# First blocks in two parts of the width, and five pieces of the last output unit ahead of the last mask

## The chip, the cores and the metric

The kernel runs on all 8 cores of one Trainium2 chip, two dies of four cores. Each core computes its own share of the tokens and reads everything else that it needs; the cores do not talk to each other. The metric is the device time of the slowest core, in microseconds.

## What is computed

One decoder layer over x (2048 tokens, width 1024). One projection gives eight groups of 512 columns; four feed a gated short convolution, four a stick-breaking attention of 8 heads of 64. An output projection, a residual and a layer norm close the layer.

```python
proj = jnp.einsum('bsd,de->bse', h_res, w_in[layer])
b_c, c_c, h_c, z_c, q, k, v, z_a = jnp.split(proj, 8, axis=-1)
conv_out = jax.nn.silu(z_c) * _short_conv(b_c, c_c, h_c, conv_w[layer])
attn_out = jax.nn.silu(z_a) * _stick_breaking_attention(q, k, v)
mix = jnp.concatenate([conv_out, attn_out], axis=-1)
sub = jnp.einsum('bse,ed->bsd', mix, w_out[layer])
h_res = _layer_norm(DEEPNORM_ALPHA * h_res + sub, ln_gain[layer], ln_bias[layer])
```

In the attention the weight of key s for query t is the sigmoid of their score times the product of (1 - sigmoid) over all keys between them, for s before t only; so a block of keys needs the sum of softplus over all later blocks, and the blocks are walked from the last one down.

## The kernel before

**Tiling.** The tokens are 16 blocks of 128; each core owns 16 tokens of every block as queries (256 in all), and computes keys and values of all blocks itself. The width of 1024 is 8 chunks of 128 (DCH), over which every projection is summed. Each fp32 operand is split in two fp16 halves, a high one by ScalarE (ACT, `split_high`, L949) and a low one by VectorE (DVE, `split_low`, L1112), which also signals that the operand may be used (`split_done`). Each product is then three: high by high, high by low, low by high.

**The first blocks.** Value units of blocks 15, 14, 13, 12 and key units of the four head pairs of the same tile (FIRST, 8 units in 8 PSUM banks) are computed first. Their twelve operands are x15, x14, x13, x12 (the blocks of x), V0 to V3 and K0 to K3 (128 columns each of the value and key weights). PARTS cuts the 8 chunks of each into parts: SP's queue (L658) loads part 0 of all twelve, then part 1 of all, then part 2, in the order x15, V0, V1, x14, V2, V3, x13, x12, K0 to K3. After ten warm-up products (L880) TensorE goes through the parts in the same way. Within a part `first_values` and `first_keys` issue, in this order: block 15 with V0 and V1 (256 columns), block 14 with the same, block 15 with V2 and V3, block 14 with the same, block 13 and block 12 with all four (512 columns), then K0 to K3 (512 columns). Ahead of each group stands a wait on `split_done` for the newest operand. Three products per chunk belong to a group. The value groups write PSUM tiles named arg (L781), the key groups sums, o_acc and proj (L791). The conversions of ACT and DVE follow the order of the loads, one per load. A first unit is taken from its bank by ACT and DVE once its last part is done.

**The rest.** 24 steps follow, each with a block of keys: the mask product with a triangle (`sums_within`, L843), sums over the block (L833), the values of the step before (`values`, L872), the scores of the step after next (L821). Between them stand pieces (eighths) of the remaining projection units (`unit_piece`, L771), dealt out to the steps by FILL. The last three units are a value unit and the two output units ("o", 0) and ("o", 1), each 18 products of 512 columns. `fill_steps` gives all eight pieces of ("o", 1) to the last step (23), and then moves the first LAST_AHEAD of them to the end of step 22, which puts them in front of the mask product of step 23. After it on TensorE come the other pieces, `values(22)`, 18 products of the second row tile (L920), `values(23)`, which waits for the low half of step 23's weights (ACT L1016 and L1025, then POOL L1370), and the rest of the output.

Of the kernel before, what the change touches and what calls it, by code (L numbers as in the profile page):

```python
# [32 lines left out]
DCH = D_MODEL // PART  # L33
# [92 lines left out]

LAST_AHEAD = 3


def fill_steps():

    steps, u0 = [[] for _ in range(NS)], NPRE
    for units, first, last in FILL:
# [4 lines left out]
        u0 += len(units)  # L140
    steps[LAST_STEP - 1] += steps[LAST_STEP][:LAST_AHEAD]
    del steps[LAST_STEP][:LAST_AHEAD]
    return steps
# [80 lines left out]
ATTN_PART = PART_OF_CHUNK[CHUNKS]  # L224
LAST_CHUNKS = list(range(CHUNKS + HP, 2 * CHUNKS))
FIRST_BLOCKS = range(NTB - SUB, NTB)
PARTS = [slice(0, 2), slice(2, 5), slice(5, DCH)]


def x_loads(blk):  # L230
    return [("x", blk, part) for part in range(len(PARTS))] if blk in FIRST_BLOCKS else [("x", blk, None)]


def w_loads(group, chunk):
    return [("w", group, chunk, part) for part in range(len(PARTS))] if group in (G_V, G_K) else \
        [("w", group, chunk, None)]


def needs_of(unit):
# [11 lines left out]
    if kind == "v":  # L251
# [3 lines left out]
        needs = [(part.start * PIECES // (2 * DCH), [load for group in together for load in group[i:i + 1]])  # L255
                 for i, part in enumerate(PARTS)]
        return needs + [(PIECES // 2 + part.start * PIECES // (2 * DCH), x_loads(top - 1)[i:i + 1])
                        for i, part in enumerate(PARTS)]
    if kind == "za":
# [122 lines left out]
def plan_ring():  # L382
# [4 lines left out]
    for i, load in enumerate(LOADS + [None] * (ROWS + 2)):  # L387
# [6 lines left out]
        tenants[slot].append((i, whole))  # L394
        early_part = whole != i and load[-1] < len(PARTS) - 1
        counts[slot] += not early_part
# [25 lines left out]
def layer_program(nc, x_own_rows, x_own, x_blocks, w_blocks, conv_taps_in, future_in, w_out, ln_gain, ln_bias, out):  # L422
    with ExitStack() as ctx:
# [135 lines left out]
        def chunks_of(load):  # L559

            return slice(0, DCH) if load[-1] is None else PARTS[load[-1]]

# [903 lines left out]
```

## Time and profile before

| | |
|---|---|
| time, median of 2 runs | 334.32 us (321.54 and 347.1) |
| the profiled execution's own time | 321.45 us |
| its span, slowest core (core 4) | 319.7 us |
| spans of the eight cores | 317.4 to 319.7 us |
| TensorE busy | 310.3 us, 97% of the span |
| VectorE, ScalarE, GpSimd busy | 214.8, 190.7, 51.0 us |
| DMA | 34.19 MB, mean 107 GB/s |

The span runs from the first to the last instruction of a core. A row of a timeline gives the start, the duration, the engine, the line of the kernel, the operation, what it writes and reads, and in brackets how long the engine stood idle ahead of it and which instruction ended that. PE is TensorE, PEld its load of weights. Where the time between the starts of two products is shorter than the duration of one, they are pipelined; then the distance of the starts tells the rate.

### The profile page before, as it was taken

Reading aid. Unit: us, or ns where it says so; the run is one execution under the profiler, and the core shown is the slowest. Engines: PE = TensorE matmul, PEld = TensorE weight load, DVE = VectorE, ACT = ScalarE, POOL = GpSimd, SP = SyncE. Lnnn points to the kernel's source line nnn. Section 1 sums busy time; section 2 is a strip of 40 time slices with the busy share of each in tenths; the row PEclk is TensorE's granted clock in tenths of the full one; section 3 lists DMA queues with packets and bytes.
Section 4 is the critical chain, followed back from the end, with each engine's and each line's share of the span. In section 5 each row is a group of like instructions: output and inputs, shape, how many; then the busy total and the mean of one; then the engine's idle time right before and its main releaser. Section 6 shows DMA issues by size and latency. Waiting matters only on the chain.

```text
span 319.7 us, 7268 instructions; the slowest of 8 cores (317.4 to 319.7 us)
## 1 busy us (share of the span) xinstructions
PE 310.3 (97%) x3118; PEld 199.4 (62%) x3118; DVE 214.8 (67%) x351; ACT 190.7 (60%) x270; POOL 51.0 (16%) x47
## 2 busy tenths in 40 slices
PE   7999999999999999999999999999999999999990
PEld 2564647745667566558884687557867587774440
DVE  2566596567837566546359293939988979889076
ACT  4566575365645555655466389838586767777220
POOL 2000000000101110202110110223531114242202
PEclk9999999999999999999999999999999999999998
DMA  5899990155500131042142140031223321201103
GB/s 136 257 248 286 331 327 16 68 199 199 178 21 10 60 131 68 2 131 95 41 133 71 65 129 5 21 114 38 95 72 127 134 69 66 68 2 68 66 0 132
DMA packets 13568, 34.19 MB, mean 107 GB/s; under 512 B 1760, under 2 KB 6368, under 8 KB 13536
## 3 DMA queue, kind: packets, MB, share of 16 engines
q1 hardware_dynamic: 13536, 33.73, 32.7%
q8 instruction: 24, 0.39, 0.5%
q14 instruction: 8, 0.07, 0.1%
HBM read 32.68 MB, written 1.05 MB: 105 GB/s over the span
## 4 chain that ended last, share of the span: by engine, by line
PE 90%; DVE 7%; DMA 1%; issue 0%; DVEq 0%; ACT 0%; SPq 0%
PE proj L771 60%; PE arg L781 7%; PE arg L843 4%; PE arg L821 4%; PE o_acc L872 4%; PE proj L791 3%; PE arg L920 2%; PE sums L833 2%; PE o_acc L791 2%; PE sums L791 2%; DMA raw<-in_w_blocks_dram 1%; DVE sp_lo L1160 1%; DVE sp L1185 1%; DVE stats L1310 1%; DVE raw L1306 1%; DVE w_lo L1112 1%
## 5 line engine op out<-in xcount | busy, mean ns | idle before, releaser
L1370 POOL TENSOR_TENSOR wt_lo<-wt,wt_hi 128x640 f16<-128x640 f32 (+11 forms) x24 | 37.5, 1562 | 234.5 <-ACT wt_hi L1025 234.5
L771 PE MATMUL proj<-xo_hi,w_hi 128*128 128x256 f16 (+1 forms) x192 | 53.3, 278 | 0.0
L771 PE MATMUL proj<-xo_hi,w_lo 128*128 128x256 f16 (+1 forms) x192 | 53.2, 277 | 0.0
L771 PE MATMUL proj<-xo_lo,w_hi 128*128 128x256 f16 (+1 forms) x192 | 53.2, 277 | 0.0
L771 PE MATMUL proj<-w_hi,xt_hi 128*128 128x256 f16 (+1 forms) x160 | 47.1, 295 | 0.0
L771 PE MATMUL proj<-w_lo,xt_hi 128*128 128x256 f16 (+1 forms) x160 | 47.1, 294 | 0.0
L771 PE MATMUL proj<-w_hi,xt_lo 128*128 128x256 f16 (+1 forms) x160 | 47.1, 294 | 0.0
L1185 DVE SCALAR_TENSOR_TENSOR sp<-sums,sp 1x160 f32<-1x160 f32 (+10 forms) x84 | 27.6, 328 | 28.2 <-PE sums L833 27.2
L1007 ACT ACTIVATE sp_hi<-sp 128x512 f16<-128x512 f32 (+11 forms) x25 | 19.5, 782 | 37.2 <-DVE sp L1185 36.1
L771 PE MATMUL proj<-xt_hi,w_hi 128*128 128x512 f16 x96 | 36.5, 380 | 0.0
L771 PE MATMUL proj<-xt_lo,w_hi 128*128 128x512 f16 x96 | 36.4, 379 | 0.0
L771 PE MATMUL proj<-xt_hi,w_lo 128*128 128x512 f16 x96 | 36.4, 379 | 0.0
L1112 DVE SCALAR_TENSOR_TENSOR w_lo<-raw,w_hi 128x1024 f16<-128x1024 f32 (+2 forms) x31 | 33.3, 1099 | 2.1 <-ACT w_hi L949 2.1
L1016 ACT ACTIVATE wt<-arg,p_bias 128x640 f32<-128x640 f32 (+11 forms) x24 | 20.7, 861 | 17.5 <-PE arg L843 17.5
L949 ACT ACTIVATE w_hi<-raw 128x1024 f16<-128x1024 f32 (+2 forms) x31 | 28.2, 934 | 1.9 <-DMA raw<-in_w_blocks_dram 1.9
L1153 DVE SCALAR_TENSOR_TENSOR sp<-arg,sp 128x512 f32<-128x512 f32 (+11 forms) x25 | 21.9, 879 | 4.4 <-ACT sp L998 3.9
L1160 DVE TENSOR_TENSOR sp_lo<-sp,sp_hi 128x512 f16<-128x512 f32 (+11 forms) x25 | 23.2, 933 | 0.3
L1145 DVE TENSOR_SCALAR sp<-arg 128x512 f32<-128x512 f32 (+11 forms) x25 | 22.0, 882 | 0.8
L1122 DVE SCALAR_TENSOR_TENSOR k_all<-proj,k_all 128x512 f16<-128x512 f32 x14 | 9.6, 688 | 18.3 <-ACT k_all L962 18.1
L771 PEld LDWEIGHTS proj<-xo_hi,w_hi 128*128 128x128 f16 x192 | 18.7, 98 | 4.8 <-issue 0.9
L994 ACT ACTIVATE sp<-sp 128x512 f32<-128x512 f32 (+11 forms) x25 | 19.2, 771 | 3.5 <-DVE sp L1145 3.5
L771 PEld LDWEIGHTS proj<-xo_lo,w_hi 128*128 128x128 f16 x192 | 18.8, 98 | 3.3
(148 smaller groups left out, 584.5 us busy)
## 6 DMA issues: line engine op xcount, KB each, us to landing
raw<-in_w_blocks_dram SPq DMA_DIRECT2D x20, 512.0 KB, 4.6
raw<-in_x_blocks_dram SPq DMA_DIRECT2D x8, 512.0 KB, 5.0
raw<-in_w_out_dram SPq DMA_DIRECT2D x8, 512.0 KB, 3.9
k_all<-in_w_blocks_dram SPq DMA_DIRECT2D x8, 192.0 KB, 7.0
raw<-in_x_own_dram SPq DMA_DIRECT2D x4, 288.0 KB, 8.2
k_all<-in_w_blocks_dram SPq DMA_DIRECT2D x2, 512.0 KB, 9.8
v_all<-in_w_blocks_dram SPq DMA_DIRECT2D x2, 512.0 KB, 11.5
k_all<-in_x_blocks_dram SPq DMA_DIRECT2D x2, 512.0 KB, 13.5
```

The costliest lines, as they stand in the source:

```text
L771: last = mm(unit_banks[bank(u)][:, cols], lhs, rhs, start=start, stop=stop, skip_group_check=True)
L781: last = mm(unit_banks[bank(u)][:, cols], lhs, rhs, start=start, stop=stop, skip_group_check=True)
L791: last = mm(unit_banks[bank(u)][:, cols], lhs, rhs, start=start, stop=stop, skip_group_check=True)
L949: nc.scalar.activation(split_place(i)[0], raw_view(i), ACT.Copy, scale=split_scale(i))\
L1007: nc.scalar.activation(seen(sp_hi[:, n % 2, :], n)[:, heads, :], seen(sp[:, n % 2, :], n)[:, heads, :], ACT.Copy).then_inc(sph_done, 1)
L1016: nc.scalar.activation(seen(wt[:, :], n), seen(arg[n % 2][:, :], n), ACT.Exp, bias=p_bias[:, :], scale=1.0 / ROOT).then_inc(wt_done, 1)
L1112: stt(out=lo, in0=raw_view(i), scalar=split_scale(i), in1=hi, op0=ALU.mult, op1=ALU.subtract)\
L1145: nc.vector.tensor_scalar(seen(sp[:, n % 2, :], n)[:, heads, :], seen(arg[n % 2][:, :], n)[:, heads, :], 1.0 / ROOT, EXP_CLAMP, ALU.mult, ...
L1153: stt(out=e, in0=seen(arg[n % 2][:, :], n)[:, heads, :], scalar=1.0 / ROOT, in1=e, op0=ALU.mult, op1=ALU.max).then_inc(sp_done, 1)
L1160: nc.vector.tensor_tensor(*(seen(t[:, n % 2, :], n)[:, heads, :] for t in (sp_lo, sp, sp_hi)), ALU.subtract).then_inc(spl_done, 1)
L1185: last = stt(out=at, in0=sums_of(n - 1, slice(row, row + 1), half), scalar=CARRY_MAX, in1=at, op0=ALU.min, op1=ALU.add)
L1370: nc.gpsimd.tensor_tensor(seen(wt_lo[:, n % 2, :], n), seen(wt[:, :], n), seen(wt_hi[:, n % 2, :], n), ALU.subtract).then_inc(wtl_done, 1)
```

## The change

Two numbers. The 8 chunks of the first blocks' operands are cut into parts of three and five chunks instead of two, three and three; and LAST_AHEAD is five instead of three.

```diff
-LAST_AHEAD = 3
+LAST_AHEAD = 5
...
-PARTS = [slice(0, 2), slice(2, 5), slice(5, DCH)]
+PARTS = [slice(0, 3), slice(3, DCH)]
```

On SP's queue, at its start, the rows of before are these (raw, k_all and v_all are the buffers that take the raw operands; 128x256 is two chunks, 128 KB; the weights of V0 and V1 are the second row, V2 and V3 the fourth):

```order
L658 DMA raw<-in_x_blocks_dram 128x256
L658 DMA raw<-in_w_blocks_dram 128x256 x2
L658 DMA raw<-in_x_blocks_dram 128x256
L658 DMA k_all<-in_w_blocks_dram 128x256 x2
L658 DMA v_all<-in_x_blocks_dram 128x256 x2
L658 DMA k_all<-in_w_blocks_dram 128x256 x2
L658 DMA v_all<-in_w_blocks_dram 128x256 x2
L658 DMA raw<-in_x_blocks_dram 128x384
```

and of the changed kernel these:

```order
L658 DMA raw<-in_x_blocks_dram 128x384
L658 DMA raw<-in_w_blocks_dram 128x384 x2
L658 DMA raw<-in_x_blocks_dram 128x384
L658 DMA k_all<-in_w_blocks_dram 128x384 x2
L658 DMA v_all<-in_x_blocks_dram 128x384 x2
L658 DMA k_all<-in_w_blocks_dram 128x384 x2
L658 DMA v_all<-in_w_blocks_dram 128x384 x2
L658 DMA raw<-in_x_blocks_dram 128x640
```

The first twelve loads have three chunks (192 KB) each, and twelve loads of five chunks (320 KB) follow, 24 in place of 36. ACT's and DVE's conversions change in the same way, and on TensorE each group has nine products in the first part and fifteen in the second.

On TensorE, around the mask product of the last step (L843), with + for the changed kernel and - for the one before:

```order
 L771 MATMUL proj<-w_hi,v_all 128x512 x2
 L771 MATMUL proj<-w_lo,v_all 128x512
-L771 MATMUL proj<-w_hi,v_all 128x512
+L771 MATMUL proj<-w_hi,v_all 128x512 x2
+L771 MATMUL proj<-w_lo,v_all 128x512
+L771 MATMUL proj<-w_hi,v_all 128x512 x2
+L771 MATMUL proj<-w_lo,v_all 128x512
 L843 MATMUL arg<-sp_hi,tri 128x512 x2
 L843 MATMUL arg<-sp_lo,tri 128x512 x2
```

Five products of the unit ("o", 1) now stand ahead of L843 that stood behind it.

## Rows read from the trace of the kernel before

**Rows 1.** The page's part 4, the chain that ended last by engine.
```profile
PE 90%; DVE 7%; DMA 1%; issue 0%; DVEq 0%; ACT 0%; SPq 0%
```

**Rows 2.** The view of waits, TensorE, core 4; us in total, times, longest.
```profile
PE o_acc L880 <- POOL wt_hi L1357: 1.4, 1, 1.4
PE arg L781 <- DVE w_lo L1112: 0.7, 1, 0.7
PE arg L843 <- DVE sp_lo L1160: 0.2, 1, 0.2
```

**Rows 3.** The view of cores; span and granted clock.
```profile
core 1: 318.4 us, clock 0.993
...
core 4: 319.7 us, clock 0.997
```

**Rows 4.** The timeline of TensorE, core 4; start us, us, instruction.
```profile
6.53 0.39 PE L781 MATMUL arg<-w_hi,xt_hi 128*128 128x256 f16 x1 [0.69 <-DVE w_lo L1112]
6.71 0.42 PE L781 MATMUL arg<-w_lo,xt_hi 128*128 128x256 f16 x1
...
10.44 0.27 PE L781 MATMUL arg<-w_lo,xt_hi 128*128 128x256 f16 x1
10.54 0.27 PE L781 MATMUL arg<-w_hi,xt_lo 128*128 128x256 f16 x1
```

**Rows 5.** Timeline of TensorE, three rows of core 1, then two of core 5.
```profile
6.67 0.28 PE L781 MATMUL arg<-w_hi,xt_hi 128*128 128x256 f16 x1 [0.84 <-DVE w_lo L1112]
6.79 0.27 PE L781 MATMUL arg<-w_lo,xt_hi 128*128 128x256 f16 x1
...
8.50 0.28 PE L781 MATMUL arg<-w_hi,xt_hi 128*128 128x256 f16 x1 [0.34 <-DVE w_lo L1112]
...
5.62 0.27 PE L781 MATMUL arg<-w_hi,xt_hi 128*128 128x256 f16 x1
5.73 0.27 PE L781 MATMUL arg<-w_lo,xt_hi 128*128 128x256 f16 x1
```

**Rows 6.** The timeline of core 4, SP's queue, ACT and DVE.
```profile
1.24 0.90 SPq L658 DMA_DIRECT2D raw<-in_w_blocks_dram  x2
...
5.16 0.85 ACT L949 ACTIVATE w_hi<-raw 128x256 f16<-128x256 f32 x2 [1.58 <-DMA raw<-in_w_blocks_dram]
...
5.61 0.85 DVE L1112 SCALAR_TENSOR_TENSOR w_lo<-raw,w_hi 128x256 f16<-128x256 f32 x2 [1.57 <-ACT w_hi L949]
...
7.88 0.43 DVE L1112 SCALAR_TENSOR_TENSOR w_lo<-k_all,w_hi 128x256 f16<-128x256 f32 x1 [0.53 <-ACT w_hi L949]
```

**Rows 7.** Groups by form, 2 to 52 us, ACT, DVE; busy, mean.
```profile
L949 ACT ACTIVATE w_hi<-raw 128x384 f16<-128x384 f32 x4 | 1.9, 518 | 0.3 <-DMA raw<-in_w_blocks_dram 0.3
...
L949 ACT ACTIVATE w_hi<-raw 128x256 f16<-128x256 f32 x2 | 0.8, 416 | 1.6 <-DMA raw<-in_w_blocks_dram 1.6
...
L1112 DVE SCALAR_TENSOR_TENSOR w_lo<-raw,w_hi 128x384 f16<-128x384 f32 x4 | 2.1, 557 | 0.3 <-ACT w_hi L949 0.3
...
L1112 DVE SCALAR_TENSOR_TENSOR w_lo<-raw,w_hi 128x256 f16<-128x256 f32 x2 | 0.9, 426 | 1.6 <-ACT w_hi L949 1.6
```

**Rows 8.** DMA, 2 to 6 and 20 to 24 us; packets, MB, share.
```profile
q1 hardware_dynamic: 899, 0.83, 79.8%
...
q1 hardware_dynamic: 818, 1.12, 97.3%
```

**Rows 9.** The chain that ended last, the second part's value blocks.
```profile
18.91 7.82 PE arg L781 x54
```

**Rows 10.** DMA view of the first 18 us.
```profile
DMA packets 3115, 3.48 MB, mean 193 GB/s; under 512 B 337, under 2 KB 3115, under 8 KB 3115
```

**Rows 11.** The timeline of core 4 around the last mask.
```profile
294.24 0.60 PE L843 MATMUL arg<-sp_hi,tri 128*128 128x512 f16 x2 [0.16 <-DVE sp_lo L1160]
...
297.59 2.12 POOL L1370 TENSOR_TENSOR wt_lo<-wt,wt_hi 128x1024 f16<-128x1024 f32 x1 [4.56 <-ACT wt_hi L1025]
...
302.51 0.40 PE L872 MATMUL o_acc<-wt_hi,v_all 128*32 128x256 f16 x8
```

## The prediction

> **What bounds the kernel now.** I read the page first: TensorE carries 90% of the chain that ended last [rows 1]. The view of waits says how little it stands still: 1.4 us for the constants, 0.7 us for the first weights, 0.2 us ahead of the last mask [rows 2]. In between, some 285 us, it never waits, so whatever is lost before its first real product moves everything behind it by the same amount; nothing behind can give it back. Third, the view of cores: the time is that of core 4, 319.7 us; the next slowest has 318.4 us [rows 3]. The timeline of core 4 tells why. Its ten warm-up products are over at 5.84 us, its first product on data starts 0.69 us later, at 6.53 us, and 256-column products then stand 0.21 us apart (the 1.2 GHz level) until some 10.2 us (the row at 10.44 us is fast); from there they stand 0.11 us apart (2.4 GHz) [rows 4]. So 3.6 us ran at half speed, which cost 1.8 us. Cores 1 and 5 run their first data products 0.11 us apart at once [rows 5]. The spans fit: core 4 less core 1 is 1.3 us, which is 1.8 us of slow clock less the 0.14 us by which it started earlier and less core 1's second wait of 0.34 us.
>
> **Part one: two parts instead of three.** Removed: 12 transfers on SP, 12 ACT conversions (L949), 12 DVE conversions (L1112) and a third round of waits on TensorE. The same bytes and the same products remain. The first part grows from two chunks to three, so each of its 12 loads from 128 to 192 KB.
>
> (a) *The start.* TensorE's first data product needs x15, V0 and V1 of part 0, all three loaded and split. On core 4 SP issued V0 and V1 from 1.24 us, ACT began on V0 at 5.16 us, and DVE was done with V1 at 5.61 + 0.85 = 6.46 us [rows 6]; the product starts 0.07 us later. What the larger part adds: (i) 3 x 64 KB = 0.19 MB more must land before it. The DMA engines moved 0.83 MB in the 4 us from 2 to 6 us, 207 GB/s, so 0.93 us. (ii) ACT's piece goes from 416 to 518 ns and DVE's from 426 to 557 ns [rows 7]: the last ones of each lie on the path, 0.10 + 0.13 = 0.23 us. Together 1.2 us. Bounds: if landing is set by latency and not by bytes, only 0.23 us is left; if the whole 3.9 us from V1's issue (1.24 + 0.45 = 1.69 us) to ACT's start on it (5.58 us) grows by half, it is 1.95 + 0.23 = 2.2 us. I take 1.2 us, since the queue was busy for 79.8% of these 4 us [rows 8] and so was mostly working on bytes. SP's issues cost no more (0.45 us each, by count and not by size).
>
> Larger packets do gain something. From 2 to 6 us 899 packets took 79.8% of 16 engines, 57 ns each for 0.92 KB (16 bytes per ns and engine); from 20 to 24 us 818 packets took 97.3%, 76 ns each for 1.37 KB, 18 bytes per ns [rows 8], 12% better. Applied to the three larger loads (0.58 MB at 207 GB/s is 2.8 us) that gives back 0.3 us, which stays in the range.
>
> The Trainium skill, page "DMA: Bandwidth & Descriptors", section "Bandwidth", holds that larger transfers come nearer the peak and that small ones are dominated by their descriptors. By that rule alone the merged loads would be pure gain; the trace agrees in direction (the 12% above), but it is a rule on throughput, and what TensorE waits for here is the first three loads.
>
> (b) *The second need in part 0.* After nine products on block 15 and nine on block 14 TensorE needs V3, the sixth load. On core 4 DVE was done with V3 at 7.88 + 0.43 = 8.31 us [rows 6]. With 6 x 64 KB = 0.39 MB more at 207 GB/s (1.86 us) and 0.23 us for the larger pieces that becomes 10.4 us. TensorE would start at 7.7 us. With 18 products 0.213 us apart it asks for V3 at 11.6 us: no wait. At the fast level they take 18 x 0.11 = 2.0 us, it asks at 9.7 us and waits 0.7 us. Core 1 shows the before of that: its second wait was 0.34 us [rows 5]; it would be 10.5 - 9.8 = 0.7 us, 0.3 us more. Core 1 ends at 318.4 + 1.2 + 0.3 = 319.9 us, and core 4 stays the slowest. Later needs have room: in the three-chunk part of before the four value blocks take 7.82 us [rows 9] and the four key blocks as long, 15.6 us or 5.2 us for a chunk of all twelve operands, against 12 x 64 KB = 0.77 MB of loads per chunk, 3.7 us at 207 GB/s.
>
> (c) *The merged second part.* TensorE asks for it at 7.7 + 15.6 + some 1.8 us of slow clock, near 25 us. SP's queue delivers in the same order, and part 0 and the first three loads of part 1 are 12 x 192 + 3 x 320 KB, 3.26 MB; before, 3.48 MB had landed by 18 us [rows 10]. No wait. Its units end spaced wider, so their eight conversions on ACT and DVE get easier; they cost nothing before, and nothing now.
>
> **Part two: five pieces ahead of the last mask.** Eleven instead of six of the 18 products of the last output unit stand ahead of L843 of step 23: five products of 512 columns, 5 x 0.216 = 1.08 us, are moved. Before, TensorE waited 0.16 us there for DVE's sp_lo (L1160). That wait goes: -0.16 us; the mask starts 1.08 - 0.16 = 0.92 us later. Behind it are queued ACT's exponential, wt_hi and POOL's wt_lo, which ended at 297.59 + 2.12 = 299.71 us, while the product that needs it (L872) began at 302.51 us [rows 11]. Of these 2.8 us of cover 0.92 us are used. If the cover were gone, the move would cost up to 0.92 us. DVE and ACT stand idle there, and nothing else waits for the mask.
>
> **Sum**, on core 4, against this execution's own 321.45 us (span 319.7 us and 1.7 us around it): +1.2 (start) + 0 (second need, hidden by the slow clock) - 0.16 (mask) = +1.0 us, so 322.5 us. The slow stretch is taken as long as before, 3.6 us from the first data product. The two runs shown are 321.54 and 347.1 us, median 334.32; the execution that I can read agrees with the lower one, and the forecast is for that level.
>
> **The rivals.**
>
> *A. The clock rises still later.* In core 4 the level rose only 3.6 us after data products began, with a gap of 0.69 us ahead of them. Now the gap would be 1.9 us, and on cores already fast a second wait of 0.7 us follows. If the slow stretch of the slowest core doubles, it costs another 1.8 us: 324.3 us; with the start at its upper bound (+1.0) 325.3 us. Against it: core 1 had a gap of 0.84 us and stayed fast. Chance 0.22.
>
> *B. Not slower.* Either the start is bound by latency (only the +0.23 us of the conversions, less 0.16 us: 321.5 us), or no core has the late rise, so that a core such as 1 sets the end (319.9 - 0.16 + 1.7 = 321.5 us), or both (320.3 us). It decides where V1's DVE piece ends: below 6.7 us it is this case. For the second speaks that core 4 alone of the cores read here had the full loss. Chance 0.22. The Trainium skill, page "TensorE: Matmul & The Clock Gate", Part 1, says that the number of slow products at the start differs from run to run and should not be fitted to a fixed count; the trace agrees across cores, with 3.6 us on core 4 and none on core 5.
>
> *C. A later stall opens*, in the merged part or behind the mask, over 6 us in all. Nothing in the trace points to it: 0.03.
>
> **Numbers.** The forecast (+0.4 to +2 us) has 0.53, A 0.22, B 0.22, C 0.03. Range 320.6 to 325.2 us: from both halves of B together to A with a late start. A difference under about 2% (6.4 us) can hardly be told from none; only C leaves that band. Faster by over 2% 0.01, within 2% 0.96, slower by over 2% 0.03.
>
> **What would show it.** Right: on every core the end of V1's DVE piece, and TensorE's first data product, 0.9 to 1.5 us later; a wait of some 0.7 us for w_lo after 18 products on cores that run fast; no wait at the start of part 1; no wait at L843 of step 23, and L872 of the last step still not waiting for POOL. Wrong: a first product before 7 us on core 4, a wait between 20 and 290 us, or a wait for wt_lo at the end.

## The result, and the profile after

| | before | after |
|---|---|---|
| median of the runs | 321.36 us (22 runs) | 323.35 us (23 runs) |
| ratio, 95% interval | | 1.0083 (1.0066 to 1.0099) |
| profiled execution | 321.45 us | 324.13 us |
| its span, slowest core | 319.7 us (core 4) | 322.4 us (core 7) |
| spans of the cores, mean | 318.1 us | 320.15 us |

Seven of before's 22 runs took near 347 us and 15 near 321 us, the level of the forecast; the ratio leaves runs like the seven out. It says 0.0083 x 321.4 = 2.7 us slower, and so do the two profiled executions. That is within 2%, and clear of the noise.

From the page of the changed kernel: the span, the busy time of TensorE, its granted clock in 40 slices (tenths), and the chain that ended last.

```profile
span 322.4 us, 7232 instructions; the slowest of 8 cores (318.5 to 322.4 us)
...
PE 310.2 (96%) x3118; PEld 200.0 (62%) x3118; DVE 214.1 (66%) x339; ACT 189.4 (59%) x258; POOL 51.0 (16%) x47
...
PEclk9699999999999999999999999999999999999997
...
PE 93%; DVE 3%; DMA 2%; SPq 0%; DVEq 0%; issue 0%; ACT 0%
```

TensorE's work is what it was (310.2 us against 310.3). The second slice of the clock row, 8 to 16 us, is a 6. In the kernel before every slice but the last was a 9. The view of cores, to be held against [rows 3]:

```profile
core 1: 318.8 us, clock 0.994
...
core 4: 320.4 us, clock 0.996
core 5: 318.5 us, clock 0.995
...
core 7: 322.4 us, clock 0.983
```

The waits of TensorE on the slowest core, us in total, times, longest ([rows 2] before):

```profile
PE arg L781 <- DVE w_lo L1112: 3.8, 1, 3.8
PE o_acc L880 <- POOL wt_hi L1357: 1.4, 1, 1.4
```

The wait ahead of the first data product is 3.8 us, in place of the 0.7 us of core 4 before. The wait at L843 is gone. There is no wait between the first products and the end.

The timeline of core 7 around its first data product; a row gives start and duration, and in brackets the idle time ahead of it ([rows 4, 6] before):

```profile
4.25 0.81 PE L880 MATMUL o_acc<-wt_hi 128*128 128x512 f16 x3
...
7.08 1.12 ACT L949 ACTIVATE w_hi<-raw 128x384 f16<-128x384 f32 x2 [2.87 <-DMA raw<-in_w_blocks_dram]
...
7.63 1.15 DVE L1112 SCALAR_TENSOR_TENSOR w_lo<-raw,w_hi 128x384 f16<-128x384 f32 x2 [2.83 <-ACT w_hi L949]
...
8.84 0.40 PE L781 MATMUL arg<-w_hi,xt_hi 128*128 128x256 f16 x1 [3.78 <-DVE w_lo L1112]
...
9.03 0.42 PE L781 MATMUL arg<-w_lo,xt_hi 128*128 128x256 f16 x1
```

and the rows in which its clock comes back:

```profile
14.36 0.29 PE L781 MATMUL arg<-w_hi,xt_lo 128*128 128x256 f16 x1
14.48 0.27 PE L781 MATMUL arg<-w_hi,xt_hi 128*128 128x256 f16 x1
```

Here is the whole event. DVE has V1's low half ready at 7.63 + 1.15 = 8.78 us, and the first data product starts at 8.84 us. Its 256-column products then stand 0.21 us apart (the 1.2 GHz level) until 14.4 us, when they change to 0.11 us. The ten warm-up products show that this core had been at the fast level before: they were over at 5.06 us, where a core that is slow throughout (core 4, before and after) needs until 5.84 us. The windows of the same core give the granted clock, which is the number behind the count in brackets; ahead of it stands TensorE's busy time, behind it the busy share of the DMA engines and their GB/s:

```profile
0.00:5.00 5.00, 3.62 (x10) 1.00 0.57 46
5.00:6.00 1.00, 0.06 (x1) 1.00 1.04 250
6.00:7.00 1.00, 0.00 (x0) 1.00 0.94 350
7.00:8.00 1.00, 0.00 (x0) 0.78 1.07 398
8.00:9.00 1.00, 0.16 (x1) 0.50 1.16 327
9.00:14.00 5.00, 5.00 (x25) 0.50 0.90 203
14.00:15.00 1.00, 1.00 (x9) 0.81 1.01 323
15.00:20.00 5.00, 5.00 (x27) 1.00 1.00 309
```

The last three warm-up products, 512 columns each, took 0.81 us together, the fast level. (The record itself says 1.00 from the start, also where products of other cores stood at the slow distance, as on core 4; it is the first change in it that tells something.) The granted clock fell to one half between 7 and 8 us, while TensorE stood idle, and came back between 14 and 15 us. Cores 0, 2, 3 and 6 have one shorter stretch at 0.50 (on core 0 from 7.8 to 11.2 us). On cores 2 and 3 the fall came only 0.9 and 0.3 us after the first data product: the idle time was over, and a few products had run fast. Core 4 lost nothing, because its warm-up products had never reached the fast level; it rose at 10.8 us, 2.7 us after its first data product. Only cores 1 and 5, whose waits were shortest (1.87 and 0.90 us), ran all their data products fast, and they have the shortest spans.

Three numbers for each of the eight timelines make the account: the start of the first data product, the time for which data products then stood at the 1.2 GHz distance (distances of 0.20 us or more), and later waits within the first part.

| mean of 8 cores (slowest core) | before | after | difference, as time |
|---|---|---|---|
| first data product, us | 6.13 (6.53) | 7.65 (8.84) | +1.5 (+2.3) |
| then at 1.2 GHz, us | 0.9 (3.6) | 2.5 (5.3) | +0.8 (+0.9), one half of it |
| later waits in the first part, us | 0.06 (0) | 0.17 (0) | +0.1 (0) |
| wait at L843, us | 0.1 (0.2) | 0 (0) | -0.1 (-0.2) |
| sum | | | +2.3 (+3.0) |
| spans | 318.1 (319.7) | 320.15 (322.4) | +2.05 (+2.7) |

The terms come out some tenths high; the rest of the difference is not accounted for.

### The profile page after: what moved, and what is told of

Its sections match the earlier page's. It is cut to its first block, busy times and chain, and to the rows that moved or that the text cites. A ratio compares the mean times of both kernels' runs of the same rounds, so it can differ in the third digit from the quotient of the medians.

```text
span 322.4 us, 7232 instructions; the slowest of 8 cores (318.5 to 322.4 us)
## 1 busy us (share of the span) xinstructions
PE 310.2 (96%) x3118; PEld 200.0 (62%) x3118; DVE 214.1 (66%) x339; ACT 189.4 (59%) x258; POOL 51.0 (16%) x47
## 4 chain that ended last, share of the span: by engine, by line
PE 93%; DVE 3%; DMA 2%; SPq 0%; DVEq 0%; issue 0%; ACT 0%
PE proj L771 62%; PE arg L781 7%; PE arg L843 5%; PE arg L821 4%; PE o_acc L872 4%; PE proj L791 3%; PE sums L833 2%; DMA raw<-in_w_blocks_dram 2%; PE arg L920 2%; PE o_acc L791 2%; PE sums L791 2%; DVE stats L1310 1%; DVE raw L1306 1%; DVE raw L1320 0%; PE proj L920 0%; DVE raw L1340 0%
```

## The experiments

Twelve kernels, in three groups of four: e1 to e4, e5 to e8, e9 to e12. The kernels of a group ran on one chip, each group on another one, so a ratio is always to the kernel before in the same group. On these three chips before's median was 328.3, 325.5 and 328.6 us, since their granted clock also sags between 15 and 60 us, in every kernel.

### One edit at a time

**e1_parts_only**: before with the new parts.

```diff
-PARTS = [slice(0, 2), slice(2, 5), slice(5, DCH)]
+PARTS = [slice(0, 3), slice(3, DCH)]
```

> Only the parts changed (3 and 5 chunks), LAST_AHEAD stays 3. Theory (later first product, about 1.5 us, and a granted clock that falls to 1.2 GHz after the longer gap, about 1 us; the mask edit gives 0.16 us back): ratio to before 1.0088, so some 2.8 us slower, with the 0.2 us wait at L843 back. Rival (the moved pieces at the last mask cost the time): ratio 1.000.

Measured: ratio 1.0074 (1.0047 to 1.0100); first data product at 7.48 us and 2.6 us at 1.2 GHz, means of the cores. The parts carry the loss.

**e2_ahead_only**: before with the other edit.

```diff
-LAST_AHEAD = 3
+LAST_AHEAD = 5
```

> Only LAST_AHEAD = 5, parts stay 2, 3, 3. Theory: 0.16 us faster than before (ratio 0.9995), no wait at L843 of the last step. Rival (the moved pieces cost the time): 1 to 2.5 us slower, ratio 1.003 to 1.008.

Measured: ratio 1.0000 (0.9981 to 1.0019), and no wait at L843. The rival that this edit costs the time falls. Its gain of 0.16 us is seen in the trace but is smaller than this interval.

### The gap and the clock

**e4_before_warm6**: before with a longer gap and nothing else.

```diff
-WARM_UP = 10
+WARM_UP = 6
```

> The kernel before with 6 warm-up products in place of 10: loads and parts as before, TensorE's gap ahead of the first product on data longer by 4 x 0.427 = 1.7 us. Theory (a long gap costs clock by itself): the first product on data starts as before, 5 to 6.6 us, but several cores run it at 1.2 GHz for 3 to 6 us: 1 to 2 us slower than before (ratio 1.003 to 1.006). Rival (the gap costs nothing, only the start counts): ratio 1.000 or slightly below, as cores that had their weights early can start before 5.6 us.

Measured: ratio 1.0035 (1.0017 to 1.0054). V1 was ready no later (5.71 us against 5.85 us in the kernel before, means of the cores), and data products began at 5.77 us on average, but then stood at 1.2 GHz for 3.4 us. Core 5's timeline shows the gap of 2.46 us between the last two warm-up products and the first data products, and those 0.21 us apart:

```profile
3.06 1.06 PE L880 MATMUL o_acc<-wt_hi 128*128 128x512 f16 x2
6.58 0.40 PE L781 MATMUL arg<-w_hi,xt_hi 128*128 128x256 f16 x1 [2.46 <-DVE w_lo L1112]
6.77 0.42 PE L781 MATMUL arg<-w_lo,xt_hi 128*128 128x256 f16 x1
```

So with loads, parts and data as before, four products less that compute nothing cost 1.1 us: what TensorE does ahead of its data has a price of its own. The way it came about differs from core 7 above, though. The six warm-up products took 2.74 us on every core, which is the slow level throughout, so on six cores the clock had nothing to fall from and rose late; cores 0 and 2 began their data products fast, and core 0 fell at 8.7 us. The edit makes the gap longer and the work ahead of it shorter in one, and this run can't part the two.

**e3_changed_warm20** and **e9_changed_warm15**: the changed kernel with the gap filled.

```diff
-WARM_UP = 10
+WARM_UP = 20
```

> The changed kernel with 20 warm-up products in place of 10, so that TensorE has work until about 7.4 us and the gap ahead of its first product on data is below 1 us on most cores. Theory (part of the loss is the clock falling after a gap): no stretch at a granted clock of 0.50 after 7 us on nearly all cores, 1 to 1.5 us faster than the changed kernel (ratio to before 1.004 to 1.005); the first product on data starts as late as in the changed kernel, about 7.7 us. Rival (the late start alone costs it all, the clock is chance): ratio to before stays 1.008.

> The changed kernel with 15 warm-up products. Theory: they end near 7 us, so the gap is below 1 us on most cores and no core runs data products at 1.2 GHz for over 1 us, while the first product still starts when V1 is split, 7.2 to 8 us; what is left of the loss is the later start: ratio to before 1.003 to 1.005, that is 1 to 1.5 us less than the changed kernel in the same call. Rival (the clock is chance): the same ratio as the changed kernel.

Measured: with 20 the ratio is 1.0041 (1.0026 to 1.0057) against 1.0074 for e1 in the same group; with 15 it is 1.0035 (1.0015 to 1.0054) against 1.0062 for e12 in its group. None of the 16 cores has a stretch of data products at 1.2 GHz. The expectation for e3 missed in one point: the 20 warm-up products kept TensorE from its data until 8.3 us on average and not 7.4 us, so that they, and not V1, set the start on seven of eight cores, as core 0's timeline shows (last warm-up products, then data products 0.11 us apart):

```profile
5.62 3.20 PE L880 MATMUL o_acc<-wt_hi 128*128 128x512 f16 x10
8.65 0.27 PE L781 MATMUL arg<-w_hi,xt_hi 128*128 128x256 f16 x1
8.77 0.27 PE L781 MATMUL arg<-w_lo,xt_hi 128*128 128x256 f16 x1
```

With 15 the start is V1's again on five of eight cores, 7.63 us on average. Core 7 of that run had the longest gap, 2.2 us, and kept its clock; its first data products:

```profile
8.50 0.28 PE L781 MATMUL arg<-w_hi,xt_hi 128*128 128x256 f16 x1 [2.22 <-DVE w_lo L1112]
8.62 0.27 PE L781 MATMUL arg<-w_lo,xt_hi 128*128 128x256 f16 x1
```

What the closed gap gives back is 1.0062 - 1.0035, 0.9 us, or 1.1 us by e1 and e3. Neither is the clock's share alone: e9 also started 0.2 us earlier than e12, and e3 0.8 us later than e1, so that the pair of e1 and e3 understates it. The intervals of the ratios overlap in both pairs. Set against each other directly, the times differ by 0.8 us (0.3 to 1.2) for e12 less e9 and by 1.1 us (0.0 to 2.2) for e1 less e3. That both pairs agree, and that the slow stretches are gone from every core, is what the finding rests on.

**e12_changed**: the changed kernel, unaltered, beside e9.

> The changed kernel itself, on the same chip as the three beside it. Ratio to before 1.007 to 1.009; first product at 7.5 us on average, products at 1.2 GHz for 3 to 5 us on most cores.

Measured: ratio 1.0062 (1.0038 to 1.0086), slightly below what was expected, with an interval that takes in 1.0083; first data product at 7.82 us on average, then 3.6 us at 1.2 GHz. Its profile shows the other way to the same loss. Six of its eight cores (all but 1 and 7) had slow warm-up products to the end, at 5.83 us, so nothing fell there: the level rose only 2.7 to 5.9 us after the first data product. The last warm-up products of core 4, and its first data product at the slow distance; it changed at 13.9 us:

```profile
3.92 1.91 PE L880 MATMUL o_acc<-wt_hi 128*128 128x512 f16 x4
8.04 0.39 PE L781 MATMUL arg<-w_hi,xt_hi 128*128 128x256 f16 x1 [2.21 <-DVE w_lo L1112]
```

In the kernel before, cores 1, 2, 3, 4 and 6 had slow warm-up products to the end too, but all except core 4 were fast by 7.1 us; with 10 warm-up products and a gap of 1.0 to 2.5 us behind them, not one of the six was before 10.0 us.

**e11_before_warm16**: the late start by itself.

```diff
-WARM_UP = 10
+WARM_UP = 16
```

> The kernel before with 16 warm-up products, which keep TensorE busy until about 7.4 us although its operands are there from 5.85 us on average: the start is late by as much as in the changed kernel, with no gap, no larger loads and no slow stretch. Theory (a later start goes to the end one for one): first product at 7.2 to 7.6 us, the slowest core's sum of start and slow time about as with the kernel before or up to 0.8 us below to 0.5 above it, median core 0.8 us later: ratio 0.999 to 1.003. Rival (a late start is absorbed behind it): ratio 0.997, as with 12 warm-up products.

Measured: ratio 1.0017 (1.0000 to 1.0033). TensorE was kept from its data until 7.18 us on average, with nothing else changed, and ran at 2.4 GHz from there. Core 1:

```profile
4.77 2.77 PE L880 MATMUL o_acc<-wt_hi 128*128 128x512 f16 x8
7.38 0.27 PE L781 MATMUL arg<-w_hi,xt_hi 128*128 128x256 f16 x1
7.49 0.27 PE L781 MATMUL arg<-w_lo,xt_hi 128*128 128x256 f16 x1
```

A late start of 1.0 us or so, set against a slow stretch that went with it, costs half a microsecond. Against e10 below, in which the start is at 6.37 us and nothing is slow either, it is 0.81 us later, and 0.0038 x 328.6 = 1.2 us slower. The times of the two runs, set against each other directly, differ by 1.2 us (0.8 to 1.7): a late start is not absorbed.

### The size of the first part

**e6_parts_4_4**, **e7_parts_1_3_4** and **e8_parts_2_6** each replace the one line; LAST_AHEAD is 3.

```diff
-PARTS = [slice(0, 2), slice(2, 5), slice(5, DCH)]
+PARTS = [slice(0, 4), slice(4, DCH)]
```

> Parts of four and four chunks, LAST_AHEAD 3. Theory (start and gap follow the size of the first part): the first product on data another 1.3 to 1.6 us later than with three chunks, near 9 us, products at 1.2 GHz for 4 to 7 us on most cores: ratio to before 1.013 to 1.018. Rival (the start is bound by the latency of a load and not by its bytes): first product near 7.8 us, ratio 1.008.

> Parts of one, three and four chunks, LAST_AHEAD 3: three parts as before, the first half as large. Theory (V1's low half is ready the earlier the smaller the first part): it is ready at 4.3 to 5.3 us, so that the ten warm-up products set the start, 5.1 to 5.84 us; but the second needs come closer, so waits of 0.5 to 1.5 us follow within the first part; ratio to before 0.997 to 1.001. Rival (latency): V1 ready at 6 to 6.5 us as before, first product unchanged.

> Two parts of two and six chunks, LAST_AHEAD 3: as few parts as in the changed kernel, the first as small as before. Theory (the loss comes from the first part's size, not from having two parts): first product on data as before, 5.6 to 6.6 us, ratio 1.000 to 1.002, the 0.2 a wait for the first operands of the six-chunk part at about 17 us. Rival (two parts instead of three cost by their larger second loads): ratio 1.005 or more, with waits of over 1 us between 15 and 30 us.

| chunks in the first part | 1 (e7) | 2 (before) | 2 (e8) | 3 (after) | 4 (e6) |
|---|---|---|---|---|---|
| V1's low half ready, mean us | 4.42 | 5.85 | 5.70 | 7.60 | 9.09 |
| first data product, mean us | 5.32 | 6.13 | 5.95 | 7.65 | 9.15 |
| at 1.2 GHz from there, mean us | 2.8 | 0.9 | 0.8 | 2.5 | 3.9 |
| later waits for the first blocks, mean us | 3.34 | 0.06 | 0.69 | 0.17 | 0.11 |
| ratio | 1.0075 | | 1.0008 | 1.0083 | 1.0062 |
| 95% interval | 1.0047 to 1.0102 | | 0.9984 to 1.0032 | 1.0066 to 1.0099 | 1.0042 to 1.0081 |

The columns of e6, e7 and e8 are from one chip, those of before and after from another, and after has LAST_AHEAD 5 as well (e1, three chunks alone: 1.0074).

The time at which V1 is ready is close to a straight line over the size, 1.4 to 1.75 us for each chunk. The rival of a fixed latency falls. Two parts with a small first one (e8) cost nothing that can be measured: the loss is due to the first part's size and not to the number of parts.

Two expectations missed. e7 was to be even with before; its start is the earliest, but TensorE then runs out of data again and again. The waits of its core 3 on the first blocks:

```profile
PE arg L781 <- DVE w_lo L1112: 2.6, 3, 1.4
PE arg L781 <- DVE xt_lo L1112: 2.0, 2, 1.4
```

A part of one chunk holds 5.2 us of products, and what follows does not arrive in time. The small part only moves the wait. And the clock fell here too, in the middle of the work: on core 3, with no wait longer than 1.4 us but several in a row, the windows have

```profile
15.00:18.00 3.00, 1.62 (x13) 0.96 0.97 344
18.00:21.00 3.00, 3.00 (x16) 0.50 1.01 309
21.00:26.00 5.00, 5.00 (x25) 0.98 0.99 295
```

and five other cores (0, 1, 4, 6, 7) have such a stretch between 14 and 21 us. e6 was to be 1.013 to 1.018 and is 1.0062. Its start is as forecast and its slow stretch near it (3.4 to 6.1 us on seven cores), 11.2 us for the sum of start, half the slow time and waits, where e8 on the same chip has 7.0 us. That is 4.2 us, but the mean of the cores' spans is only 2.1 us longer than e8's (325.1 against 323.0 us). The missing part shows between 15 and 60 us. The granted clock of core 1 in the two windows, in e6:

```profile
0.00:15.00 15.00, 10.13 (x47) 0.89 0.85 221
15.00:60.00 45.00, 45.00 (x249) 0.94 0.65 210
```

and of core 1 in e8, on the same chip:

```profile
0.00:15.00 15.00, 12.82 (x52) 1.00 0.70 195
15.00:60.00 45.00, 45.00 (x242) 0.87 0.67 219
```

From 15 to 60 us e6 had 0.94 where e8 had 0.87, which is 0.07 x 45 = 3.2 us of full clock; on core 5 it was 0.94 against 0.91, 1.4 us. The mean over all eight cores is 2.0 us, and the 2.2 us that are left fit the spans. So in this pair part of a late start was given back in the sag. It is no rule: on the two other chips e1 and e2, and e12 and e10, had the same mean clock from 15 to 60 us within 0.01, though their starts lay 1.5 us apart. Why the sag was shorter in e6 was not tried. On the chip of the profiles of before and after no core was below 1.00 from 15 to 60 us, and nothing was given back.

### A better version

**e5_before_warm12_ahead5** and **e10_before_warm12**: the parts of before, the gap closed.

```diff
-WARM_UP = 10
+WARM_UP = 12
...
-LAST_AHEAD = 3
+LAST_AHEAD = 5
```

> The kernel before with 12 warm-up products and LAST_AHEAD = 5. Theory (what matters is that TensorE has no gap before its first product on data and starts it early): the gap shrinks by 0.4 to 0.85 us, the first product starts at 6.0 to 6.7 us on all cores, no core runs data products at 1.2 GHz for over 1 us: 0.3 to 1 us faster than before (ratio 0.997 to 0.999). Rival (before, the slow stretch was chance and the extra warm-up products only delay cores that had their weights at 5.6 us): ratio 1.000 to 1.002.

> The kernel before with 12 warm-up products, LAST_AHEAD stays 3. Theory (the gain of the run with 12 warm-up products and LAST_AHEAD = 5 came from the closed gap and not from the mask): ratio 0.9975 to 0.9985. Rival (it came from the mask's edit): ratio 1.000.

Measured: with both edits 0.9977 (0.9963 to 0.9990), with the warm-up alone 0.9979 (0.9958 to 1.0000). The first data product is at 6.40 us on average, later than the 6.13 us of before, but no core has a stretch at 1.2 GHz of more than 0.6 us, and the largest sum of start, half the slow time and waits is 6.7 us in e5 where core 4 of the kernel before had 8.3 us. e5 beats both kernels: the kernel before by 0.7 us, and the changed one, whose ratio is above 1, by more. Whether the five pieces have a part in it these intervals can't tell.

## Why the prediction was right and wrong

The forecast was +1.0 us; the ratio says +2.7 us. The time of 323.35 us lies in the range and the direction held, but the size was under half of the measured one. Step by step:

- **The step that failed: the slow stretch "taken as long as before, 3.6 us from the first data product".** I took the clock as something that only had to rise, and priced the longer gap at nothing. The clock also falls, in the gap or soon after it. Core 7 had the fast level in its warm-up products and lost it between 7 and 8 us; five cores of eight lost it. On the mean of the cores this is worth 0.8 us, on the slowest 0.9 us; e9 beside e12, and e3 beside e1, give 0.9 and 1.1 us for the closed gap. Rival A had the price (another 1.8 us, 324.3 us) and the place, with a chance of 0.22, but as a later rise. In the profile of the changed kernel that is not what happened on the five cores; in that of e12 it is, on six of eight. Both come with the same longer gap, and both are gone when it is filled. The evidence I set against it, that core 1 "had a gap of 0.84 us and stayed fast", was misread: its ten warm-up products also took 4.45 us, the slow level to the end, and it was fast only behind the gap. And 0.84 us says nothing about gaps of two to four microseconds. The Trainium skill, page "TensorE: Matmul & The Clock Gate", Part 1, states that 1.2 GHz is what TensorE has by default and activity releases it; the trace agrees (1.00, then 0.50 in the idle time, then 1.00). By that page the longer gap itself was the thing to price, and I used the page only for the chance in the rise.
- **The core.** "Core 4 stays the slowest" failed too. Core 4's own span rose by 0.7 us only, near the forecast's 1.0 us: its start moved by 1.5 us, but its slow stretch was 1.1 us or so shorter, since the rise came at 10.8 us where it had come at 10.3 us. The time is that of the worst of eight cores, and which one that is changes from run to run (core 7 in the profiled execution of the changed kernel, others in its other runs). A sum on one core, however exact, leaves that out.
- **The start, too small.** +1.2 us was forecast; V1's low half came 1.75 us later on average (5.85 to 7.60 us) and 1.54 us on core 4. ACT's start on V0, the mark of the landing, moved from 4.39 to 5.91 us on the mean of the cores, 1.52 us, which leaves 0.23 us for the conversions. On core 4 these took 1.30 us before and 1.64 us after, 0.34 us more, as V0's piece on ACT lies on the path too. The term that was mis-sized is the landing: 1.52 us for 0.19 MB, which is 130 GB/s and not the 207 GB/s of 2 to 6 us. The gain of 12% by larger packets did not come. The trace shows something that the sum has no term for. The first row is core 4 before, the second core 4 of the changed kernel; the last number is GB/s:

```profile
3.40:4.60 1.20, 1.20 (x4) 1.00 0.43 147
```

```profile
3.40:4.60 1.20, 1.20 (x4) 1.00 0.00 0
```

  For 1.2 us the DMA engines of that core moved nothing, although V0, issued from 1.24 us on, had not landed; ACT began on it at 6.36 us. Cores 0, 2 and 7 moved nothing in these 1.2 us either. In the kernel before every core moved something (the least was core 1 with 46 GB/s). On these four cores ACT began on V0 at 6.41 us on average, on the four without it at 5.40 us, which is 1.0 us later than before and near the forecast's 0.93 us. The profiles of e1 and e12 have an empty or nearly empty stretch of 0.8 us on four cores each. So bytes at the mean rate seem to be the right price where the engines keep moving, and the empty stretch is what was not foreseen; what causes it is open. The cores also spread wider, 6.2 to 8.8 us for V1 where it was 4.8 to 6.6 us, and the time is that of the slowest.
- **The second need, right in size, wrong in its operand.** 0.7 us were expected on cores that stay fast. Cores 1 and 5 did: they waited 0.50 and 0.88 us. But it was x14 they waited for (xt_lo), after nine products, and not V3 after eighteen. Core 1, and core 5 with its first data product:

```profile
8.79 0.28 PE L781 MATMUL arg<-w_hi,xt_hi 128*128 128x256 f16 x1 [0.50 <-DVE xt_lo L1112]
```

```profile
6.27 0.28 PE L781 MATMUL arg<-w_hi,xt_hi 128*128 128x256 f16 x1 [0.90 <-DVE w_lo L1112]
...
8.31 0.28 PE L781 MATMUL arg<-w_hi,xt_hi 128*128 128x256 f16 x1 [0.88 <-DVE xt_lo L1112]
```

  On the other cores the late start or the slow clock hid it, as was said for core 4.
- **The merged second part, right.** (12 x 192 + 3 x 320 KB are 3.34 MB and not 3.26 MB, which changes nothing against the 3.48 MB.) The chain that ended last passes from the first part into the second without a wait: the first row below is the value blocks of part 0 (10.68 us, with the slow stretch in it), the second its last key blocks, which end at 27.28 us, the third the value blocks of part 1.

```profile
8.84 10.68 PE arg L781 x54
...
23.40 3.88 PE proj L791 x18
27.29 13.03 PE arg L781 x90
```

- **The mask, right.** L843 has no wait ahead of it, POOL's wt_lo ends at 303.65 us, and the product that needs it starts at 305.36 us: of 2.8 us of cover 1.7 us are left, where 1.9 us were expected ([rows 11] before).

```profile
298.18 0.59 PE L843 MATMUL arg<-sp_hi,tri 128*128 128x512 f16 x2
...
301.52 2.13 POOL L1370 TENSOR_TENSOR wt_lo<-wt,wt_hi 128x1024 f16<-128x1024 f32 x1 [5.30 <-ACT wt_hi L1025]
...
305.36 0.40 PE L872 MATMUL o_acc<-wt_hi,v_all 128*32 128x256 f16 x8
```

## What to carry to other kernels

Price the start of a kernel by two things: when the first operands are ready on the slowest core, and what TensorE does until then. Here larger first loads delayed the first product by more than their bytes at the mean rate, and the longer gap cost clock for what follows, by a fall or by a later rise; warm-up products that ran until the operands arrived gave 0.7 to 1.1 us back, and the transfers saved gave nothing that shows. Take the slowest of all cores, not the one that was slowest before. Ask of each idle time that an edit lengthens what the clock did in the longest such idle time seen, and where there is none as long, take the loss as possible and put it in the sum's bounds.

## What was not expected of the hardware

- In the changed kernel five cores whose TensorE was at 2.4 GHz fell to 1.2 GHz around an idle time of 2.2 to 3.8 us, three in it or at its end and two up to 0.9 us behind it, and then ran 3 to 5.5 us of products at that level; with gaps of 1.9 and 0.9 us (cores 1 and 5) it stayed fast. That is no sharp bound: core 7 of e9 kept its clock over a gap of 2.2 us, and core 3 of e7 lost it after several waits of at most 1.4 us.
- Cores that were still at 1.2 GHz when the gap began mostly stayed there through it: core 6 of e12 had a gap of 1.5 us and rose 2.7 us after its first data product, core 4 a gap of 2.2 us and rose after 5.9 us. Core 1 of the kernel before, with a gap of 0.84 us, was fast from its first data product.
- On the three chips of the experiments the granted clock also went below 1.00 after 15 us, under dense products on all cores. From 40 to 52 us on core 0 of e1:

```profile
40.00:52.00 12.00, 12.00 (x47) 0.81 0.41 147
```

  The Trainium skill, page "TensorE: Matmul & The Clock Gate", Part 1, describes a limit at 13/16 of the clock when three cores or more of a die run dense products; the 0.81 agrees with it. On the chip of the profiles of before and after it did not appear, and on core 0 of e1 it was over soon: 0.99 from 52 to 70 us, with the products as dense.
- The landing of the first three loads grew by 1.52 us for 0.19 MB more, 130 GB/s, while the same queue moved 302 GB/s from 10 to 14 us in the kernel before (core 4). On four of the eight cores of the changed kernel no DMA packet moved for 1.2 us in the middle of it.
